# Pooling mixer of a diffusion trunk: squares added before one sum on TensorE, bias through the band product, scaled copies on two engines

### What does this kernel compute?

```python
def pool_mixer(h, w, b, scale):           # windows 2, 4, 8, 16 over tokens, one per group of 256 channels
    ...
        outs.append(s / cnt)              # centred mean over the window
    pooled = jnp.concatenate(outs, axis=-1).astype(h.dtype) - h
    y = jnp.einsum('blgd,gde->blge', pooled.reshape(B, L, N_POOL_GROUPS, POOL_GROUP_DIM), w).reshape(B, L, C) + b
    return y * scale

def conv_ffn(h, w_up, conv_w, conv_b, w_down):
    a = dwconv(h @ w_up, conv_w, conv_b)  # width 3
    val, gate = a[..., :FFN_HIDDEN], a[..., FFN_HIDDEN:]
    return (jax.nn.silu(gate) * val) @ w_down

# layer 1
hx = modulate(rmsnorm(x, norm_w[1, 0]), sh1, sc1)
x = x + g1 * pool_mixer(hx, pool_w, pool_b, pool_scale)
hx2 = modulate(rmsnorm(x, norm_w[1, 1]), sh2, sc2)
x = x + g2 * conv_ffn(hx2, ffn_w_up[1], ffn_conv_w[1], ffn_conv_b[1], ffn_w_down[1])
```

### What was edited?

The eight blocks of squares are added on VectorE by three instructions, and TensorE sums the one block that is left, between the third and the fourth token product. The bias no longer goes through ScalarE: it comes from memory as rows of a new tile `y_bias`, which is added to `y_shift`, and a row of ones in the tail's band matrix carries it through the band product. The shift product therefore writes the shift to partitions 1 to 31 of each 32 and zero to the first. Of the eight scaled copies `xa` for the second FFN, ScalarE now makes the odd ones.

```diff
+        y_bias = at("y_bias", [P, AU], 43.375 * KB)
...
                     sp.dma_start(band[:, :], band_d[:, :]).then_inc(pool_in, 16)
+                    sp.dma_start(y_bias[:, :], pbias_d[:, :]).then_inc(pool_in, 16)
...
@@ def norm_act(act, k) @@
                 if m == 0 and k:
                     act.wait_ge(pss_ready, 1)
+                if k and m % 2:
+                    act.activation(xa[:, m, 0:w], x[:, m, a:b], ACT.Copy, scale=nA[:, GAIN[k], m:m + 1]).then_inc(xa_act, 1)
                 act.activation(nsq[:, m, 0:w], x[:, m, a:b], ACT.Square).then_inc(nsq_ready, 1)
...
@@ def pool_act(act) @@
-            act.wait_ge(mod_ready, 1)
-            act.wait_ge(py_ps, NWIN + 1)
-            for m in range(FT):
-                xs = x[:, m, HALO_L - 1:HALO_L - 1 + NP_OUT]
-                act.activation(xs, xs, ACT.Identity, bias=gb[:, m:m + 1]).then_inc(xg_ready, 1)
...
@@ def ffn_dve(l), tiles NI - 4 and NI - 2 of layer 0 @@
+                            dve.memset(shp[:, :, 0:1], 0.0).then_inc(modP_ready, 1)
+                            dve.tensor_copy(shp[:, :, 1:32], mod[:, NMOD * FT:(NMOD + 1) * FT].unsqueeze(2).broadcast_to([P, FT, 31])).then_inc(modP_ready, 1)
...
-                            dve.tensor_copy(y_shift[:, :], ps[:, SHIFT_BANK, AU:2 * AU]).then_inc(shift_kept, 1)
+                            dve.wait_ge(pool_in, 48)
+                            dve.tensor_tensor(y_shift[:, :], ps[:, SHIFT_BANK, AU:2 * AU], y_bias[:, :], ALU.add).then_inc(shift_kept, 1)
...
-                    link(dve.tensor_tensor(gs[:, :], mod[:, G1[1]:G1[1] + FT], cst[:, C_PS:C_PS + FT], ALU.mult))
-                    dve.tensor_tensor(gb[:, :], gs[:, :], cst[:, C_PB:C_PB + FT], ALU.mult).then_inc(mod_ready, 1)
+                    step(dve.tensor_tensor(gs[:, :], mod[:, G1[1]:G1[1] + FT], cst[:, C_PS:C_PS + FT], ALU.mult))
...
@@ VectorE, pooling @@
+            dve.wait_ge(nsq_ready, 2 * FT)
+            for n_k in (4, 2):
+                v = nsq[:, 0:n_k, 0:P + PT]
+                link(dve.tensor_tensor(v, v, nsq[:, n_k:2 * n_k, 0:P + PT], ALU.add))
+            dve.tensor_tensor(nsq[:, 0, 0:P + PT], nsq[:, 0, 0:P + PT], nsq[:, 1, 0:P + PT], ALU.add).then_inc(psq_ready, 1)
...
                 dve.wait_ge(pl_ps, m + 1)
-                dve.wait_ge(xg_ready, m + 1)
                 dve.scalar_tensor_tensor(x[:, m, p0:p0 + NP_OUT], pool_ps(m), gs[:, m:m + 1], x[:, m, p0:p0 + NP_OUT],
                                          ALU.mult, ALU.add).then_inc(x_ready, 1)
-                gained(1, m)
+                if m % 2 == 0:
+                    gained(1, m)
...
@@ def up_raw(l, sums) @@
-                            pe.wait_ge(xa_ready, NXA * l + k + 2)
+                            pe.wait_ge(*((xa_ready, NXA * l + (k // 2 if l else k) + 2) if l == 0 or k % 2 == 0 else (xa_act, k // 2 + 1)))
...
@@ def pool_shift() @@
-                        mm = pe.matmul(ps[32 * g:32 * (g + 1), SHIFT_BANK, AU:2 * AU], mod[:, NMOD * FT + k:NMOD * FT + k + 1].broadcast_to([P, 32]), poolw[:, k, :],
+                        mm = pe.matmul(ps[32 * g:32 * (g + 1), SHIFT_BANK, AU:2 * AU], shp[:, k, :], poolw[:, k, :],
...
-            def token_sums(ms):
-                for m in ms:
-                    pe.wait_ge(nsq_ready, FT + m + 1)
-                    pe.matmul(ps[:, TS_BANK, 0:1], nsq[:, m, 0:P], ones[:, 0:1], start=m == 0, stop=m == FT - 1, skip_group_check=True)
-                    for g in range(NWIN):
-                        mm = pe.matmul(ps[32 * g:32 * (g + 1), TS_BANK, 1:2], nsq[:, m, PB - PA:PB - PA + 32], ones[:, 0:1], start=False, stop=m == FT - 1, skip_group_check=True)
-                if ms[-1] == FT - 1:
-                    mm.then_inc(pss_ready, 1)
-
-            token_product(0)
-            token_sums(range(0, 4))
-            token_product(1)
-            token_sums(range(4, 8))
-            token_product(2)
+            def token_sums():
+                pe.wait_ge(psq_ready, 1)
+                pe.matmul(ps[:, TS_BANK, 0:1], nsq[:, 0, 0:P], ones[:, 0:1], start=True, stop=True, skip_group_check=True)
+                for g in range(NWIN):
+                    mm = pe.matmul(ps[32 * g:32 * (g + 1), TS_BANK, 1:2], nsq[:, 0, PB - PA:PB - PA + 32], ones[:, 0:1], start=False, stop=True, skip_group_check=True)
+                mm.then_inc(pss_ready, 1)
+
+            for g in range(3):
+                token_product(g)
+            token_sums()
             token_product(3)
             tail_product()
...
@@ host @@
+    pbias = np.zeros((P, AU), np.float32)
+    pbias[0::32] = a["pool_b"][0].reshape(NWIN, AU)
...
-            band[32 * g, c:c + NP_OUT] = main.sum(0)
+            band[32 * g, c:c + NP_OUT] = 1
+            band[32 * g + 1, c:c + NP_OUT] = main.sum(0)
```

More of the change, by code:

```diff
@@ L44 @@
 C_AB = 6 * FT + 2
-C_PB = C_AB + 2 * NMOD * FT
-C_PS = C_PB + FT
+C_PS = C_AB + 2 * NMOD * FT
 C_CV = C_PS + FT
@@ L69, with trunk @@
 NTAB = 2 * LT + 2
-def trunk(nc, xk, xw, cst_d, own_d, band_d, ade_d, adr_d, wkv_d, wq_d, wo_d, tab_d, ffn_d, pool_d, fn_d, out_d):
+def trunk(nc, xk, xw, cst_d, own_d, band_d, pbias_d, ade_d, adr_d, wkv_d, wq_d, wo_d, tab_d, ffn_d, pool_d, fn_d, out_d):
     fp32, fp32r = mybir.dt.float32, mybir.dt.float32r
@@ L188, in trunk @@
         gs = small("gs", [P, FT])
-        gb = small("gb", [P, FT])
         ss = small("ss", [P, 2])
@@ L245, in trunk @@
         wo_ps = sem("wo_ps"); x_ready = sem("x_ready")
-        nsq_ready = sem("nsq_ready"); nss_ready = sem("nss_ready"); nln = sem("nln"); nrb_ready = sem("nrb_ready"); nx_ready = sem("nx_ready"); nxp_ready = sem("nxp_ready"); xg_ready = sem("xg_ready")
+        nsq_ready = sem("nsq_ready"); nss_ready = sem("nss_ready"); nln = sem("nln"); nrb_ready = sem("nrb_ready"); nx_ready = sem("nx_ready"); nxp_ready = sem("nxp_ready"); psq_ready = sem("psq_ready")
         na_dve = sem("na_dve"); na_act = sem("na_act"); hm_dve = sem("hm_dve"); hm_pool = sem("hm_pool"); modB_ready = sem("modB_ready")
         up_ps = sem("up_ps"); xa_ready = sem("xa_ready"); up_fixed = sem("up_fixed"); cu_ready = sem("cu_ready"); conv_done = sem("conv_done"); silu_ready = sem("silu_ready"); g_ready = sem("g_ready")
-        dn_done = sem("dn_done"); dn_fin = sem("dn_fin"); mod_ready = sem("mod_ready")
+        dn_done = sem("dn_done"); dn_fin = sem("dn_fin"); xa_act = sem("xa_act")
         modP_ready = sem("modP_ready"); pooln_ready = sem("pooln_ready"); bw_ps = sem("bw_ps"); shift_kept = sem("shift_kept"); pss_ready = sem("pss_ready"); prs_ready = sem("prs_ready"); py_ps = sem("py_ps"); py_dve = sem("py_dve"); py_act = sem("py_act"); pl_ps = sem("pl_ps"); o_gained = sem("o_gained"); o_scaled = [sem(f"o_scaled{n}") for n in range(2)]
@@ L749, in ffn_act @@
                         if i == NI - 2:
-                            act.wait_ge(pool_in, 32)
-                            act.wait_ge(modP_ready, 1)
+                            act.wait_ge(pool_in, 48)
+                            act.wait_ge(modP_ready, 3)
                             for k in range(FT):
@@ L1527, in pool_shift @@
             def pool_shift():
-                pe.wait_ge(pool_in, 32)
-                pe.wait_ge(modP_ready, 1)
+                pe.wait_ge(pool_in, 48)
+                pe.wait_ge(modP_ready, 3)
                 for a in range(2):
@@ L1713 @@
          np.tile(a["attn_q_gain"][0], 2)[:, None], np.tile(a["attn_k_gain"][0], 2)[:, None],
-         _columns(a["ada_b"].reshape(-1)), _columns(a["pool_b"][0]), _columns(a["pool_scale"][0]),
+         _columns(a["ada_b"].reshape(-1)), _columns(a["pool_scale"][0]),
          *conv, eye, (np.arange(P)[:, None] % 32 == np.arange(2)).astype(np.float32)], axis=1)
@@ L1728 @@
     }
+    pbias = np.zeros((P, AU), np.float32)
+    pbias[0::32] = a["pool_b"][0].reshape(NWIN, AU)
+    shared["pbias"] = pbias
     tokens = np.concatenate([a["x"][0], a["ctx"][0]])
@@ L1756 @@
     nc = bacc.Bacc("TRN2", target_bir_lowering=False, num_devices=N_CORES)
-    names = ["xk", "xw", "cst", "own", "band", "ade", "adr", "wkv", "wq", "wo", "tab", "ffn", "pool", "fn"]
+    names = ["xk", "xw", "cst", "own", "band", "pbias", "ade", "adr", "wkv", "wq", "wo", "tab", "ffn", "pool", "fn"]
     args = [nc.dram_tensor(f"{n}_dram", maps[0][n].shape, mybir.dt.float32, kind="ExternalInput").ap() for n in names]
```

### What did one profiled run look like?

How to read it: one execution, slowest core, us unless ns; L and a number is a source line. 1 busy time by engine, 2 the same in 40 slices (tenths; PEclk the granted TensorE clock), 3 DMA queues, 4 the chain that set the end, 5 groups by cost and what they waited for, 6 DMA issues and landing times.

```text
span 552.1 us, 9060 instructions; the slowest of 8 cores (544.5 to 552.1 us)
## 1 busy us (share of the span) xinstructions
PE 499.8 (91%) x3558; PEld 414.4 (75%) x3558; DVE 332.2 (60%) x722; ACT 206.5 (37%) x474; POOL 41.4 (7%) x35
## 2 busy tenths in 40 slices
PE   2589979789988899989999999978999999999994
PEld 2356669567455555547989999978997899998993
DVE  0312398888686702874776546544542778986665
ACT  2425374662221435322142222111153653344544
POOL 0403333600000000000000000000000100020000
PEclk9589998899979999989999999999997999999998
DMA  8999900000743999999999999999999499999601
GB/s 239 335 341 316 337 8 0 1 0 2 229 144 126 308 333 336 341 327 327 340 332 338 341 330 337 339 338 342 341 326 340 157 321 331 342 350 327 242 1 39
DMA packets 21354, 140.84 MB, mean 255 GB/s; under 512 B 2368, under 2 KB 2496, under 8 KB 12224
## 3 DMA queue, kind: packets, MB, share of 16 engines
q1 hardware_dynamic: 21312, 140.27, 75.5%
HBM read 139.73 MB, written 0.52 MB: 254 GB/s over the span
## 4 chain that ended last, share of the span: by engine, by line
PE 56%; DMA 11%; DVE 7%; ACT 2%; issue 1%; SPq 0%; DVEq 0%; ACTq 0%
PE ps L1553 27%; DMA ada<-adr_dram 8%; PE ps L1562 7%; PE ps L1576 5%; PE ps L1484 3%; DMA slot<-ffn_dram 3%; DVE ada L797 2%; PE ps L1207 2%; PE ps L1328 2%; PE ps L1339 1%; PE ps L1622 1%; PE ps L1446 1%; DVE h L1061 1%; DVE mx L935 1%; PE ps L1478 1%
## 5 line engine op out<-in xcount | busy, mean ns | idle before, releaser
L1553 PE MATMUL ps<-h,slot 128*128 128x147 f32 (+1 forms) x1344 | 167.4, 281 | 5.9 <-DMA slot<-ffn_dram 4.6
L1553 PEld LDWEIGHTS ps<-h,slot 128*128 128x128 f32 x1344 | 164.1, 190 | 8.9 <-DMA slot<-ffn_dram 5.2
L797 DVE SCALAR_TENSOR_TENSOR ada<-ada,crow 128x1024 f32<-128x1024 f32 x60 | 72.2, 1221 | 30.8 <-DMA ada<-adr_dram 30.6
L733 ACT ACTIVATE cu<-ps,cst 128x145 f32<-128x145 f32 (+1 forms) x88 | 39.7, 462 | 99.9 <-PE ps L1553 97.9
L1084 DVE SCALAR_TENSOR_TENSOR cv<-ps,cst,cu 128x145 f32<-128x145 f32 (+1 forms) x88 | 31.5, 358 | 59.2 <-ACT cu L733 59.2
L1562 PE MATMUL ps<-gt,slot 128*128 128x145 f32 x352 | 47.3, 288 | 1.0 <-DVE gt L1103 0.8
L1562 PEld LDWEIGHTS ps<-gt,slot 128*128 128x128 f32 x352 | 44.8, 190 | 1.8 <-DVE gt L1103 1.4
L935 DVE TENSOR_REDUCE mx<-ps 128x1 f32<-128x512 f32 (+3 forms) x60 | 32.1, 591 | 11.5 <-PE ps L1328 11.5
L707 ACT ACTIVATE pr<-ps 128x588 f32<-128x588 f32 x40 | 24.4, 658 | 36.2 <-PE ps L1435 36.2
L739 ACT ACTIVATE sg<-cv 128x145 f32<-128x145 f32 (+1 forms) x44 | 14.0, 318 | 56.6 <-DVE cv L1085 56.6
L1085 DVE SCALAR_TENSOR_TENSOR cv<-ps,cst,cv 128x145 f32<-128x145 f32 (+1 forms) x88 | 31.7, 361 | 3.1
(11 more groups left out here) (212 smaller groups left out, 741.0 us busy)
## 6 DMA issues: line engine op xcount, KB each, us to landing
slot<-ffn_dram SPq DMA_DIRECT2D x44, 1536.0 KB, 19.7
ada<-adr_dram SPq DMA_DIRECT2D x60, 512.0 KB, 14.1
eu<-ade_dram SPq DMA_DIRECT2D x8, 1024.0 KB, 21.1
lu<-ade_dram SPq DMA_DIRECT2D x6, 1024.0 KB, 6.4
xb<-xk_dram SPq DMA_DIRECT2D x5, 1024.0 KB, 23.4
wq<-wq_dram SPq DMA_DIRECT2D x4, 1024.0 KB, 14.5
wo<-wo_dram SPq DMA_DIRECT2D x2, 2048.0 KB, 22.5
lp<-adr_dram SPq DMA_DIRECT2D x8, 512.0 KB, 8.4
```

Source lines behind the costliest of these rows:

```text
L733: act.activation(cu[g % 2][z][:, 0:w - 2], ps[:, 2 * (g % 2) + z, 1:w - 1], ACT.Identity, bias=cst[:, cw(l, 3, z) + i:cw(l, 3, z) + i + 1] ...
L797: dve.scalar_tensor_tensor(w[:, :], w[:, :], 1.0, crow[:, :], ALU.mult, ALU.mult, accum_out=macc[:, f:f + 1]).then_inc(ada_dve, 1)
L1553: mm = pe.matmul(ps[:, 2 * (g % 2) + z, 0:w], slot[g % NS][:, c:c + P], h[:, k, a:b], start=k == 0, stop=k == FT - 1)
```

### How long did it take before?

| | |
|---|---|
| time, median of 3 | 553.89 us (553.11 to 554.38) |
| profiled execution | 553.92 us, span 552.1 us on the slowest core (core 5); cores 544.5 to 552.1 us |
| TensorE busy, share of span | 499.8 us, 91% |
| VectorE, ScalarE busy | 332.2 us (60%), 206.5 us (37%) |
| TensorE idle ahead of the FFN products, ended by a weight DMA | 4.6 us, all of it before the pooling |
| mean granted clock, cores 0 to 7 | 0.98, 0.953, 0.958, 0.957, 0.982, 0.947, 0.953, 0.982 |
| granted clock, 415 to 420 us | core 4 1.00, core 5 0.85, core 1 0.75 |
| granted clock, 420 to 425 us | core 4 1.00, core 5 0.50, core 1 0.57 |

### What happened to the run time?

New time over old: 0.992, so faster.

The changed kernel takes 550.1 us against 554.1 us before, each a median of four executions. The ratio is 0.992 with a 95% interval of 0.990 to 0.994, so it is faster by 0.8%. In some executions of a kernel the cores of one die, a group of four, show a lower granted clock and the time is longer, as in one of the changed kernel's four (614.7 us), and every ratio in this document leaves such executions out. The other three and a fifth took 548.7 to 550.1 us, the four before 553.1 to 554.8 us. The profiled execution took 549.5 us; its cores span 538.7 to 547.4 us, where those before span 544.5 to 552.1 us.

A forecast was written before the change was run, and what follows sets the result against it. TensorE was taken to set the pace from first FFN to first band product. From 5.8 us there, with up to 0.4 us for the bias transfer, it forecast 553.9 - 5.0 = 548.9 us, range 546.9 to 551.3 us.

The forecast's parts named there:

- 3.3 us on such cores: In the pooling, cores whose clock never fell were forecast to gain only about 3.3 us; they are not the slowest.
- the idle 0.5 us: Before the one block sum, TensorE was forecast to idle some 0.5 us, waiting for VectorE's adds.
- 5.8 us on the slowest core: First FFN's end to first band product: at full clock, ending near 419.0 instead of 424.88 us, 5.8 us earlier.
- 1.6 us for three adds: VectorE's adds over 580, 290 and 145 elements a partition, after the squares, were forecast at about 1.6 us with hand-overs.
- The strongest way to a slower kernel: Waiting for VectorE's adds lowers the clock earlier and longer, into the second FFN; near 555.5 us, slower given chance 0.02.
- The one sum: TensorE's sum of the one block left, forecast at 0.44 us and starting near 416.75 us.
- the product behind it: The fourth token product on TensorE, after the one sum, forecast at 0.86 us at full clock.
- the tail: The tail product on TensorE after the fourth token product, forecast at half of 1.87 us at full clock.
- The bias transfer: A new 128 KB transfer in the first FFN, where TensorE waits for weights, forecast to cost up to 0.4 us.
- off the chain: Bias activations and half of the scaled copies were forecast not to be on the chain of waits; no gain was assigned.

### Why was the prediction right, and what of it was mis-sized?

It was forecast that the kernel becomes faster by 5.0 us, 553.9 to 548.9 us, because TensorE sums one block of squares instead of eight and because its clock no longer falls. It became faster by 4.0 us by the medians (554.1 to 550.1 us) and by 4.4 us by the ratio of 0.992. Both mechanisms were as forecast. The size came near in part by luck, as is said below.

**The main cause: seven of eight block sums went, and with them the low clock.** With the squares added on VectorE and one sum alone, in the kernel before, the ratio was 0.992, that of the whole change. With the eight sums put back into the changed kernel it was 1.000. The stretch from the first token product to the second FFN took 12.2 to 15.3 us before and takes 9.5 to 9.6 us after.

**The two halves of the gain.** On cores whose granted clock held at 1.00 the stretch was 12.2 us, so with the clock left out the change is worth 12.2 - 9.5 = 2.7 us: seven sums of 0.48 us fewer, less the wait of 0.57 us. The forecast put 3.3 us on such cores, as it took the sums away and left out the idle 0.5 us that it had itself forecast. On the cores whose clock was at 0.50, the level of 1.2 GHz, for the longest, the stretch was 15.2 to 15.3 us before, so the clock was worth another 3.1 us at most. On two cores it was 13.9 us.

The forecast put 5.8 us on the slowest core, and 15.3 - 9.5 = 5.8 us is the difference in the stretch, but the two do not cover the same work. The sum of the forecast ended at the first band product. Up to there the slowest core before took 11.3 us and the slowest after 5.9 us, 5.5 us less. The rest came in the band products, where nothing was forecast: the first eight records of them still ran in part at the low clock before and took 1.30 us, and 1.09 us after. The line of the chain before (start us, us, what):

```profile
424.88 1.30 PE ps L1654 x8
```

**What lowered the clock.** In the stretch it fell in the kernel before and in the one with the sums put back, on 12 of 24 cores in three profiles, and never in the two kernels with the single sum. On each of the 12 it fell 4.1 to 5.8 us behind the start of the first token product. On a core whose clock held (core 4 before), the second four sums ran from 3.7 to 5.6 us behind it. The clock then stayed at 0.50 for about 3.4 us on five of the cores and for about 6.8 us on seven, which are the stretches of 13.7 to 13.9 and of 15.1 to 15.3 us. With all eight sums kept but written 128 columns wide instead of one it did not fall on any of eight cores. That run shows the one-column products as what the fall hangs on; it does not tell whether the columns or the sums' longer time (2.4 us more) held the clock up. Why it spares some cores is not shown; the sums ran there as well. The Trainium skill, "TensorE: Matmul & The Clock Gate", section "What's actually happening", has the clock gate set by how busy the engine has been. The profile's busy column is no measure of that here: it shows TensorE busy for 5.00 of 5.00 us in a stretch at 0.50, and for 4.43 us in one at 1.00.

**VectorE's adds and the new wait.** Forecast were 1.6 us for three adds and 0.5 us of idle TensorE. The adds took 1.6 us (416.35 to 417.97 us on the slowest core), and TensorE idled 0.57 us. The strongest way to a slower kernel, a wait that lowers the clock, did not come: the clock stayed at 1.00 on all eight cores. The one sum took 0.55 us where 0.44 was forecast, the product behind it 1.06 us where 0.86 was, and the tail 1.00 us where 0.94 was. About 0.4 us was missed in these, and it is what the 5.5 us lack of the forecast's 5.8 us. The product could have been priced better from the trace before: the one between the two portions of sums took 1.06 us there too.

**The bias transfer.** Up to 0.4 us was allowed for 128 KB more in the first FFN. The kernel with the added squares and without the transfer has the same ratio as the one with it, 0.992. TensorE's idle time that ends on a weight transfer is 4.1 us on the slowest core of either, and 4.6 us before. There is no cost to be seen. Nor do the bias through the band product and the shared copies gain: with them and with the eight sums the ratio is 1.000. These two were forecast to be off the chain.

**The step that was mis-sized: from a core's stretch to the slowest core.** The forecast of 5.0 us is the 5.8 us less 0.4 us for the bias transfer, which cost nothing that shows, and less another 0.4 us for which no reason was given. Without these two the miss would have been larger, so its nearness is luck in part. The sum took the 5.8 us of the core that was slowest before, as if the slowest core after would be one that gained so much and began as early. Of the changed kernel's cores the slowest reached the first token product at 414.7 us, that before at 413.5 us, so 1.2 of 5.8 us were not seen in the spans, 552.1 to 547.4 us. The kernel with the added squares alone shows the same in its profile: its slowest core reached that product at 415.8 us, 2.3 us later than before, and its span of 548.6 us is 3.5 us shorter and not 5.6 us. The late core of the changed kernel had waited for weights in the first FFN, and its clock then fell there, in the stretch from 380 to 385 us (columns: stretch, its length, busy time of the five engines' rows, granted clock, DMA share, GB/s):

```profile
370.00:380.00 10.00, 6.88 (x53) 6.67 (x54) 5.10 (x11) 1.27 (x3) 0.00 (x0) 1.00 1.01 345
380.00:385.00 5.00, 5.00 (x29) 5.00 (x28) 0.74 (x2) 0.47 (x1) 0.00 (x0) 0.66 1.03 347
```

Such a fall is not new: in the kernel before, core 7 shows a granted clock of 0.83 between 370 and 380 us. Nor is it the whole of the order. In the first 60 us the late core's clock was 0.83, and in both profiles the three cores that reached the pooling first had 1.00 there and the other five 0.80 to 0.83. The moment at which the eight cores reach the pooling is spread over 4.4 us before and 8.7 us after, and the slowest core is drawn from that. The mean over the cores is steadier: the spans went from 548.4 to 543.9 us, 4.5 us less, and the stretch from 13.8 to 9.6 us, 4.2 us less.

### What carries over to other kernels?

Price a chain of tiny matmuls by its stretch at the clock it leaves behind, not by its own time alone: here it took 3.7 us, and the half clock that came with it cost up to 3.1 us in the stretch. Partial sums over blocks that another engine can add while TensorE has real products to run are better added there, as long as the wait for them stays short beside the products taken away (0.57 us against seven sums of 0.48 us and the clock). In a kernel of several cores, read a local gain from all cores and expect the time to show something near their mean (4.2 us here) and not the gain of the best (5.8 us).

### What did the runs show of the hardware that was not expected?

TensorE's granted clock fell to half while the profile showed the engine busy without a gap, 5.00 of 5.00 us, in or just behind a run of one-column products, and it stayed at full while the engine idled for 0.57 us between wide products. It fell on five of eight cores in one profile of the kernel before and on three and four of eight in two profiles of the kernel with the sums put back, for the same instructions.

A one-column sum of a block cost 0.48 us for ten records with their weight loads, and 128 columns in each product made it 0.78 us.
